# A hybrid decoder layer on 8 cores: order of weight blocks, place of the conv norm, and PSUM banks and gating of the retention loop

### What does this kernel compute?

```python
h = rmsnorm(x, g_mix)
q, k, v, g, glu_in, q_xa, gate_logits = split(h @ w_in)
qr, kr = rope(q, pos), rope(k, pos) * HD ** -0.5             # 4 heads x 256
# retention, chunks of 128
scores = einsum('bhid,bhjd->bhij', qc, kc) * intra_decay
o = einsum('bhij,bhjv->bhiv', scores, vc) + einsum('bhid,bhdv->bhiv', qc, s) * q_decay
s = s * chunk_decay + einsum('bhjd,bhjv->bhdv', kc * k_decay, vc)
ret_out = standardize(o) * ret_gn_g * silu(g)
# conv module
u = a * sigmoid(gt)                                          # glu_in = a, gt
y = depthwise_causal_conv(u, conv_w, width=31) + conv_b      # 1024 channels
conv_out = silu(standardize(y) * ln_g + ln_b) @ w_conv_out
# cross-attention into 256 memory tokens; k, v = rmsnorm(mem) @ w_mem_kv
xa_out = softmax(q_xa @ k.T * HD ** -0.5) @ v
gates = sigmoid(gate_logits)                                 # three, s0 s1 s2
merged = gates[0] * ret_out + gates[1] * conv_out + gates[2] * xa_out
x = x + merged @ w_out
x = x + square(relu(rmsnorm(x) @ w_up)) @ w_down
y = rmsnorm(x, g_final)
```

### Which lines change?

All four gate blocks of a tile are loaded ahead of the kv blocks, and the memory's norm, the samples' norm and the kv projections are done later in the conv stage. Of the conv norm, the last three of 16 steps go into the retention loop of the first pair, and the turned rows and the samples' sums into the second pair (the samples' sums are taken at the end of the first). In the retention loop each kind of result has PSUM banks of its own; the scores of the next chunk are made after the output of this one; and the gating is re-associated: VectorE takes (o - mean) times silu(g) gain/2 in one instruction, ScalarE makes rstd (tanh + 1) as the gate, and GpSimd multiplies the two. The samples' turn ahead of the FFN is done after its seventh group. Two sample tiles get other addresses.

```diff
 def blocks_of_prompt(u):
 
-    out = [("ga", 0), ("gg", 0)]
-    out += [("kv", 0), ("kv", 1)] if u == 0 else []
-    out += [("ga", 1), ("gg", 1)]
-    out += [("kv", 2), ("kv", 3)] if u == 0 else []
+    out = [("ga", 0), ("gg", 0), ("ga", 1), ("gg", 1)]
+    out += [("kv", j) for j in range(4)] if u == 0 else []
     for j in range(2):
         out += [("q", j), ("k", j), ("v", j), ("g", j), ("s0", j)]
     out += [("qx", 0), ("qx", 1), ("s2", 0), ("s2", 1)]
...
@@ -387,6 +386,14 @@
         freed[b] = (ev, evkey)
         return (before[0].s, before[0].at(*before[1])) if before else (mm.s, 0)
 
+    rings = {}
+
+    def ring_bank(name, ids, key, ev, *evkey):
+        i = rings.get(name, 0)
+        rings[name] = i + 1
+        b = ids[i % len(ids)]
+        return b, *fixed_bank(b, key, ev, *evkey)
+
     ALL, SEVEN = (0, 1, 2, 3, 4, 5, 6, 7), (0, 1, 2, 3, 4, 5, 6)
     SIX = (0, 1, 2, 3, 4, 5)
     OT, XT, CT = 6, 7, 6
...
@@ -773,29 +783,30 @@
 
             ring["ids"] = SIX if u else ALL
             glu(0)
-            if u == 0:
-                for c in range(2):
-                    norm_T(("mem", c))
-                s_turn(("s", "h"), hs0)
             glu(1)
-            if u:
-                s_conv_turn()
             for cc in range(8):
                 if cc + 2 < 8:
                     glu(cc + 2)
+                if u == 0 and cc == 0:
+                    for c in range(2):
+                        norm_T(("mem", c))
+                    s_turn(("s", "h"), hs0)
                 if u == 0 and cc in (1, 5):
                     s_glu(cc // 4)
+                if u and cc == 0:
+                    s_conv_turn()
                 conv(cc)
                 if u and cc == 0:
                     s_group_norm()
-                if u == 0 and cc == 1:
+                if u == 0 and cc == 3:
                     memkv(0)
                     memkv(1)
                 if u == 0 and cc == 5:
                     memkT(0)
                     memkT(1)
-                    memkv(2)
-                    memkv(3)
+            if u == 0:
+                memkv(2)
+                memkv(3)
 
             ring["ids"] = ALL
 
@@ -817,15 +828,18 @@
                 blk = P + (name, j)
                 w = wblock(blk)
                 key = P + (name, j, c)
-                b, s, v = bank(key, *free, ids=SEVEN if (name, j) == ("v", 0) else None)
+                if name in ("g", "s0"):
+                    b, s, v = ring_bank(name, (5,) if name == "g" else (6,), key, *free)
+                else:
+                    b, s, v = bank(key, *free, ids=SEVEN if (name, j) == ("v", 0) else None)
                 if v:
                     pe.wait_ge(s, v)
                 group8(PS[b], lambda kc: src(kc, c), lambda kc: w[:, kc, :]).then_inc(mm.s, mm.hit(*key))
                 last_of[blk] = key
 
-            def kq(j, c):
+            def turn_keys(j, c):
                 key = P + ("kt", j, c)
-                b, s, v = bank(key, a_out, *key)
+                b, s, v = ring_bank("kt", (4, 7) if j else (4,), key, a_out, *key)
                 if v:
                     pe.wait_ge(s, v)
                 if c % 4 == 0:
...
@@ -833,8 +847,10 @@
                 for i in range(4):
                     ins = pe.transpose(PSB[b][:, C(i)], kT[:, i, C(c)], ident_b)
                 ins.then_inc(mm.s, mm.hit(*key))
+
+            def decay_scores(j, c):
                 key = P + ("sc", j, c)
-                b, s, v = bank(key, d_out, *key)
+                b, s, v = ring_bank("kt", (4, 7) if j else (4,), key, d_out, *key)
                 if v:
                     pe.wait_ge(s, v)
                 for hh in range(2):
@@ -845,7 +861,7 @@
 
             def retention_out(j, c):
                 key = P + ("o", j, c)
-                b, s, v = bank(key, d_out, *P, "gn", j, c, 1)
+                b, s, v = ring_bank("o", (0, 1), key, d_out, *P, "gn", j, c, 1)
                 if v:
                     pe.wait_ge(s, v)
                 pe.wait_ge(d_out.s, d_out.at(*P, "sc", j, c))
...
@@ -864,7 +880,7 @@
                 pe.wait_ge(a_out.s, a_out.at(*P, "kt", j, c))
                 for hh in range(2):
                     key = P + ("kv", c, 2 * j + hh)
-                    b, s, v = bank(key, d_state, *P, "S", c, 2 * j + hh)
+                    b, s, v = ring_bank("kv", (2, 3), key, d_state, *P, "S", c, 2 * j + hh)
                     if v:
...
@@ -877,6 +893,8 @@
                 rope_block("q", j)
                 if u == 0:
                     s_columns(P + ("q", j), ("s", "q", j), (d_out, "s", "q", j, "mul"), actS, ids=None if j else SEVEN)
+                elif j:
+                    s_layer_norm()
                 if j == 0:
 
                     key = P + ("ln",)
@@ -906,14 +924,15 @@
                     token_group("v", j, c, (a_out, *P, "v", j, c))
                 if u == 0:
                     s_rows(P + ("v", j), ("s", "v", j), (a_out, "s", "v", j), actS, ids=None if j else SEVEN)
-                elif j == 0:
-                    s_layer_norm()
-                kq(j, 0)
+                turn_keys(j, 0)
+                decay_scores(j, 0)
                 for c in range(NC):
                     token_group("g", j, c, (a_out, *P, "g", j, c))
                     if c + 1 < NC:
-                        kq(j, c + 1)
+                        turn_keys(j, c + 1)
                     retention_out(j, c)
+                    if c + 1 < NC:
+                        decay_scores(j, c + 1)
                     token_group("s0", j, c, (a_out, *P, "s0", j, c))
                 if u == 0:
                     s_columns(P + ("g", j), ("s", "g", j), (a_out, "s", "g", j), actS)
...
@@ -1057,6 +1075,8 @@
             for n, gr in enumerate(GR):
                 if gr[0] == "up":
                     up_group(*gr[1:])
+                    if u and n == 6:
+                        s_turn(("s", "f"), hs1)
                     if u and n % 8 == 7:
...
@@ -1186,29 +1206,30 @@
 
 
             gate(0)
-            if u == 0:
-                for c in range(2):
-                    square_x(("mem", c))
-                act.wait_ge(xsld.s, xsld.at("h"))
-                s_square(("s", "h"), xts0, hs0, 32)
-                for c in range(2):
-                    turned(("mem", c), memT)
             gate(1)
             if u:
                 halo_in(0)
-                for q in range(4):
-                    key = ("s", "X9", q)
-                    act.wait_ge(mm.s, mm.at(*key))
-                    act.activation(ext[:, 8 * q:8 * q + 8, :], p3(PSB[BANK[key]]), AF.Copy).then_inc(
-                        a_out.s, a_out.hit(*key))
-                key = ("s", "X1")
-                act.wait_ge(mm.s, mm.at(*key))
-                act.activation(flat(extn), PSB[BANK[key]][:, 0:512], AF.Copy).then_inc(a_out.s, a_out.hit(*key))
-            else:
-                s_turned(("s", "h"))
             for cc in range(8):
+                if u == 0 and cc == 0:
+                    for c in range(2):
+                        square_x(("mem", c))
+                    act.wait_ge(xsld.s, xsld.at("h"))
+                    s_square(("s", "h"), xts0, hs0, 32)
                 if cc + 2 < 8:
                     gate(cc + 2)
+                if u == 0 and cc == 0:
+                    for c in range(2):
+                        turned(("mem", c), memT)
+                    s_turned(("s", "h"))
+                if u and cc == 0:
+                    for q in range(4):
+                        key = ("s", "X9", q)
+                        act.wait_ge(mm.s, mm.at(*key))
+                        act.activation(ext[:, 8 * q:8 * q + 8, :], p3(PSB[BANK[key]]), AF.Copy).then_inc(
+                            a_out.s, a_out.hit(*key))
+                    key = ("s", "X1")
+                    act.wait_ge(mm.s, mm.at(*key))
+                    act.activation(flat(extn), PSB[BANK[key]][:, 0:512], AF.Copy).then_inc(a_out.s, a_out.hit(*key))
                 if u == 0 and cc in (1, 5):
                     s_gate_row(("s", "gg", cc // 4), AF.Sigmoid, d_out, "s", "ga", cc // 4, rows=NS)
                 if u and cc == 0:
...
@@ -1289,15 +1310,26 @@
                 if j == 0:
                     for i in range(6):
                         swish(i)
-                        if i == 5:
-                            z_turned(0)
+                else:
+                    for kc in range(8):
+                        z_turned(kc)
+                    if u:
+                        act.wait_ge(d_out.s, d_out.at("s", "gnvar"))
+                        act.activation(gns[:, 1, :], gns[:, 1, :], AF.Ln, bias=col(C_EPS)).then_inc(
+                            a_out.s, a_out.hit("s", "gnln"))
+                        act.wait_ge(d_out.s, d_out.at("s", "lnvar"))
+                        act.activation(st16[:, 4, :], st16[:, 3, :], AF.Ln, bias=col(C_EPS)).then_inc(
+                            a_out.s, a_out.hit("s", "lnln"))
```

(145 more changed lines are left out.)

### What did one profiled run look like?

One profiled execution on the slowest core, in us unless ns is written; L12 is line 12 of the kernel. 1 busy time (PEld: TensorE's weight loads), 2 busy tenths in 40 slices (PEclk: granted clock), 3 DMA queues, 4 the chain that ended last, 5 costly groups with the idle time before them and its releaser, 6 DMA issues.

```text
span 1721.2 us, 28746 instructions; the slowest of 8 cores (1698.3 to 1721.2 us)
## 1 busy us (share of the span) xinstructions
PE 1482.4 (86%) x9526; PEld 759.3 (44%) x9526; DVE 829.8 (48%) x1466; ACT 580.7 (34%) x958; POOL 589.1 (34%) x590
## 2 busy tenths in 40 slices
PE   3479876897999788989878999838989998999998
PEld 1235533444454344444434466424444544444443
DVE  2555583555263354434445455745654426344345
ACT  4112157325232154333343321385253213312012
POOL 2446433747054111111012566417672532100001
PEclk9689997999999979999989999969999999999999
DMA  9454835232377979999987764332436535644432
GB/s 229 96 107 90 135 80 117 36 64 60 52 149 149 200 185 196 188 175 179 182 198 175 193 131 85 67 88 35 74 50 126 89 50 123 103 66 66 74 50 105
DMA packets 168630, 198.59 MB, mean 115 GB/s; under 512 B 7662, under 2 KB 152302, under 8 KB 168314
## 3 DMA queue, kind: packets, MB, share of 16 engines
q0 software_dynamic: 92544, 106.31, 40.4%
q1 hardware_dynamic: 75946, 90.45, 17.3%
HBM read 265.68 MB, written 39.31 MB: 177 GB/s over the span
## 4 chain that ended last, share of the span: by engine, by line
PE 64%; DMA 17%; DVE 7%; issue 5%; POOL 3%; ACT 3%; SPq 0%; DVEq 0%; POOLq 0%; ACTq 0%
PE ps L461 54%; DMA srs<-S32s 6%; DMA wbuf<-w_in 4%; DMA S32s<-sret 4%; PE ps L738 3%; DMA xin<-xp 3%; DVE td L1693 1%; DVE hs L1451 1%; DVE yv L1678 1%; DVE td L1735 1%; PE ps L969 1%; PE ps L936 1%; DVE yv L1681 1%; PE ps L871 1%; PE ps L559 1%
## 5 line engine op out<-in xcount | busy, mean ns | idle before, releaser
L461 PE MATMUL ps<-actT,wbuf 128*128 128x512 bf16 x2304 | 537.3, 392 | 30.3 <-DMA wbuf<-w_in 22.5
L461 PE MATMUL ps<-wbuf,actT 128*128 128x512 bf16 x1536 | 361.9, 387 | 11.5 <-DVE td L1735 4.2
L461 PEld LDWEIGHTS ps<-actT,wbuf 128*128 128x128 bf16 x2304 | 227.8, 101 | 312.6 <-issue 70.3
L461 PE MATMUL ps<-wbuf,rT 128*128 128x512 bf16 x1024 | 233.4, 385 | 9.2 <-ACT e_s L1131 8.9
L461 PEld LDWEIGHTS ps<-wbuf,actT 128*128 128x128 bf16 x1536 | 150.1, 99 | 184.6 <-issue 29.5
L1933 DVE SCALAR_TENSOR_TENSOR rT<-ps,ta 128x512 bf16<-128x512 f32 x128 | 88.5, 691 | 170.8 <-ACT ta L1414 170.8
L461 PEld LDWEIGHTS ps<-wbuf,rT 128*128 128x128 bf16 x1024 | 98.7, 99 | 129.2 <-issue 20.5
L2060 POOL TENSOR_TENSOR Ab<-wtab,chant 128x1152 bf16<-128x1152 bf16 x64 | 133.6, 2121 | 56.5 <-PE ps L738 56.5
L1414 ACT ACTIVATE ta<-ps 128x512 f32<-128x512 f32 x128 | 76.4, 597 | 204.4 <-PE ps L461 203.5
L1953 DVE TENSOR_TENSOR merged<-ps,merged 128x512 f32<-128x512 f32 x128 | 88.2, 690 | 114.5 <-PE ps L461 113.0
L1693 DVE TENSOR_TENSOR td<-ps,cs 128x512 f32<-128x512 f32 x128 | 79.7, 682 | 22.0 <-PE ps L461 16.5
(11 more groups left out here) (236 smaller groups left out, 1947.0 us busy)
## 6 DMA issues: line engine op xcount, KB each, us to landing
wbuf<-w_in POOLq DMA_DIRECT2D x40, 1024.0 KB, 12.1
S32s<-sret SPq DMA_DIRECT2D x32, 512.0 KB, 5.7
srs<-S32s SPq DMA_DIRECT2D x32, 512.0 KB, 9.0
wbuf<-w_up POOLq DMA_DIRECT2D x16, 1024.0 KB, 13.7
wbuf<-w_dn POOLq DMA_DIRECT2D x16, 1024.0 KB, 10.2
xin<-xp SPq DMA_DIRECT2D x24, 512.0 KB, 7.0
Kb<-ck POOLq DMA_DIRECT2D x16, 512.0 KB, 12.1
Vb<-cv POOLq DMA_DIRECT2D x16, 512.0 KB, 13.2
```

The lines of the kernel that those rows point to most:

```text
L461: ins = pe.matmul(out, lhsT(kc), rhs(kc), start=kc == 0, stop=kc == 7)
```

### How long did it take before?

| | before |
|---|---|
| time, median of 2 runs | 1742.0 us (1728.29 to 1755.71) |
| the profiled execution's own time | 1722.79 us |
| its span on the slowest core | 1721.2 us |
| busy TensorE, VectorE, ScalarE, GpSimd | 1482.4, 829.8, 580.7, 589.1 us |
| granted clock, mean of each core | 0.943 to 0.949 |
| one group of eight 128x512 matmuls in the chain | 1.73 us |

### What was predicted before the run?

TensorE was taken to bound the kernel (1482.4 us busy of 1721.2). Start 18, conv norm 51, retention loops 19 and samples' turn 4 us sum to 92 us, from between 1722.8 and 1742 to 1640 us, range 1605 to 1690.

### Faster or slower?

New time over old: 0.9732, so faster.

The changed kernel takes 1684.96 us (median of 11 runs, 1674.07 to 1806.7) where the kernel before takes 1733.27 us (median of 10, 1718.81 to 1850.75). The ratio is 0.9732 with a 95% interval of 0.9698 to 0.9766: faster by 2.7%, 46 us; the two medians are 48 us apart. The longest times belong to a slower state of the chip, in which half of the cores show a lower granted clock (0.84 in the run of 1806.7 us), and the ratio is of the other runs alone.

The account below looks back on a forecast made before the run.

Parts of the forecast that it names:

- Start: Start of the kernel, up to the conv: earlier gate blocks and later norms and kv projections save net 18 us.
- The wait for the samples' rows: At the start: TensorE's 17.1 us wait for hs shrinks by 10 us, as tap matrices move later too.
- the stretch from 109 to 130 us: At the start: TensorE's gap waiting for gate block ga 1 closes, saving 11.6 us of idle and 2 of clock.
- The expected wait for the later tap matrices: At the start: seventh tap matrices, built behind a wait for ga 1's slot, lose about 6 us.
- Conv norm: First head pair of both tiles: 16 and 25 us of idle and 10 us of clock go, 51 in all.
- 10 us of clock: First head pair during the conv norm: granted clock of 0.61 and 0.67 recovers, saving 10 us.
- Retention loops: Retention loops: power and one GpSimd product leave the normalised output's path, output banks free earlier; saves 19 us.
- The samples' turn ahead of the FFN: Ahead of the FFN: moving the samples' turn into the FFN gives 4 us.
- The strongest way to the other side: No gain: single banks cost 2 us in each of 32 chunks, kv and tap waits return 30 us; about 1775 us.
- single banks: Retention loops: one bank each for g, s0 and turned keys delays TensorE 2 us in each of 32 chunks.

Follow-up runs that it names:

- the old start: Changed kernel with the old order of first weight blocks and old places of memory's and samples' norms, kv projections and samples' conv turn: 1703.7 us, ratio 0.9844.

### Why was the prediction right in direction and wrong in size?

The forecast was 1640 us, 92 us faster; the kernel took 1684.96 us against 1733.27, 48 us faster by the medians and 46 us by the ratio. The direction held and the time lies just inside the range of 1605 to 1690 us, but only half of the forecast gain came.

The main cause of the gain is the new gating in the retention loop. With the old gating put back alone, the kernel takes 1714.5 us, ratio 0.9931, against 1684.96 us and 0.9732 with it: 2.0% or 34 us, the largest share of any part, and without it hardly any gain is left. Before, one chunk was one full turn of GpSimd (three products of 1.27 us, the power of 0.69 us, and 1.31 us waiting for VectorE, which waited for the power), 6.2 us; in the second pair it is 5.2 us now, TensorE's own pace. This is what the gating is worth on top of the new banks and order; with the old ones it was not tried.

The main cause of the missing half is that three of the conv norm's steps were put into the first pair's retention loop, their swishes ahead of the state casts in ScalarE's queue. There the first chunks take 7.7, 9.4, 9.4 and 6.9 us in place of 5.0 to 5.7, and the loop 49 us against 37.6 with the norm's parts put back out of it, in both tiles: 23 us lost (core 4). Moving only the three swishes behind the gate of their chunk brought the kernel to 1669.12 us, 16 us of it back, with the same work. The Trainium skill, PSUM — Partial Sum Buffer, section Engine vs sequencer instructions, says "ScalarE/VectorE/GpSimdE queues are strict FIFO"; the trace agrees: ScalarE stands idle for 4.54 us at a swish while the casts behind it have their input.

Point by point:

- Start, 18 us forecast: right in its sum, wrong in its terms, so partly luck. Tile 1's channel sums came 14.7 us earlier (median of the cores), and the kernel with the old start takes 1703.7 us, 19 us more. The wait for the samples' rows, priced at 10 us, shortened by 0.6 (17.1 to 16.5 us). What came instead is more from the weight blocks: TensorE's waits for them fell from 22.5 to 5.3 us (core 7) where 11.6 us were forecast, and the stretch from 109 to 130 us is now busy throughout at a granted clock of 1.00 (core 3; 9.44 of 21 us at 0.73 before). The expected wait for the later tap matrices came, 5.3 us.
- Conv norm, 51 us forecast (16 and 25 us of idle time behind ScalarE's v copies, and 10 us of clock): the step that failed. The stalls did go: in tile 2 the q, k and v stage fell from 61.6 to 35.5 us, and with the parts moved the first state increment comes 22.1 us (tile 1) and 23.1 us (tile 2) sooner behind the channel sums than with them put back. ScalarE's time for one value copy and one swish, forecast at 1.8 us, was read nearly rightly; a pair of them took 1.70. But the forecast priced only what left that stage, and put no price on where it went: 23 us in the loops, and 5.4 us in tile 2, where the second pair's v copies now stand behind turned rows. The 10 us of clock did not come either. From before to after, TensorE's busy time between the channel sums and the first state increment, which a lower clock would lengthen, fell by 1.3 and 1.6 us; its idle time fell by 16.5 and 17.5 us. With all these parts put back the kernel takes 1706.69 us, so the spreading was worth 22 us, not 51.
- Retention loops, 19 us forecast: mechanism and size right where the norm steps are absent. With the norm's parts back in their old place the four loops take 148.8 us against 166.3 before, 17.5 us. In the changed kernel they take 170.9 us, more than before, because of the steps above. The forecast named the earlier free banks as well; banks and order with the old gating bring nothing (second pair 44.7 and 45.2 us, against 41.3 and 42.2 before).
- The samples' turn ahead of the FFN, 4 us forecast: TensorE's wait of 6.4 us there (23.5 less 17.1) is gone; from the second tile's output projection to the end the median core saves 2.6 us.
- The strongest way to the other side named single banks. They do cost a little: with one bank for keys and scores in the second pair too, its loops grew by 1.4 and 2.6 us, not by the 2 us in each chunk that was feared. The kernel took 1700.95 us, and some 9 us of that rise stay unplaced.
- Not forecast: 12 us given back later. Tile 1's output projection and FFN, where the samples' states stream, became some 6 us longer in the medians; why was not tried. The second tile's conv stage became 6 us longer, 4.3 us of it a new wait of the first q projection for a PSUM bank that VectorE still reads (accQ). The retention loops no longer draw from the common ring, so the ring stands at another place there. That is argued from the order of the banks; only that the old start does not remove it was measured (101.3 us, against 102.8 in the changed kernel and 96.8 before).

One way of adding up comes near the result: 19 us of the start, 22 of the spreading, 17.5 of the loops and 2.6 of the samples' turn, less the 12 given back, make 49 us. Gating 34, spreading 22 and start 19 us, each measured by taking it out of the changed kernel, make 75 and do not add up to the gain. The 34 us are counted from a kernel that is slower in its loops than the one before (200.6 us against 166.3), so a part of them only makes good what the norm steps, the banks and the order cost without the gating.

### What carries over to other kernels?

When work is moved out of a stalled stage, price the place it goes to: ask what each moved instruction waits for there, and what stands behind it in the same engine's queue. An instruction of 1 us that waits for another engine's later step costs its wait, on every turn of a loop that carries state. In a loop, look for the engine whose turn has no slack and take a dependent step off it; a scale that can be applied by another engine at the end need not stand at the front of the chain. Banks and order gave nothing here without that. And where an engine mostly stands in a stretch, the low mean clock of the stretch is no measure of what the clock costs: compare busy times instead.

### What did the runs show of the hardware?

A VectorE instruction that reads two tiles in SBUF can take many times its length while GpSimd builds the tap matrices. In the changed kernel's timeline (core 7):

```profile
61.03 16.64 POOL L2095 TENSOR_TENSOR Ab<-wtab,chant 128x1152 bf16<-128x1152 bf16 x8
61.15 17.59 DVE L1481 SCALAR_TENSOR_TENSOR hs<-xts,sml,rowg 64x1024 bf16<-64x1024 f32 x1 [0.53 <-POOL sml L2054]
```

The same form over 128 partitions took 1.28 us just ahead of it. It started 0.12 us after GpSimd's first product and ended 1.1 us after the eighth. In the kernel before the same instruction took 17.59 us as well, 0.13 us behind the first of eight such products. The Trainium skill, SBUF — State Buffer, section SBUF: two separate sides, says that the pair of ports that these two engines share is an exclusive lock and not a split of bandwidth; the trace agrees, and VectorE's instruction was done only behind all eight products of 2.12 us each. That is why the wait for the samples' rows kept its 16.5 us when it was moved: the tap matrices moved with it.
